# Reordering low-rank products, a recurrence and the first attention item, with a third buffer for residual rows

## The chip, the core and the metric

The kernel runs on one core of a Trainium2 chip. The metric is the device time of one execution in microseconds (us). The engines are TensorE (PE, with PEld for its weight loads), VectorE (DVE), ScalarE (ACT), GpSimd (POOL) and SyncE (SP); SP, ACT and POOL also issue the DMAs. Each engine runs its instructions in order and waits on semaphores. All data is float32, and every matmul is issued as two PE instructions.

## The reference

One layer of a hybrid decoder step on a prompt of 2048 tokens and 8 samples of 4 tokens each (32 more columns, 2080 in all), model width 1024:

```
h = rmsnorm(x);  z = h @ w_in            # columns shared out among four mixers and their gates
A: forgetting attention, 4 heads x 64    # prompt causal; samples over 8192 cached tokens each
B: RWKV-7 recurrence, 4 heads x 64       # w, a from low-rank products: tanh(wd) @ rw_wup, ad @ rw_aup
C: multi-scale causal pooling            D: Conformer convolution
x = x + concat(oA*silu(gA), oB*silu(gB), oC*silu(gC), oD*silu(gD)) @ w_out
y = rmsnorm(x)
```

In the recurrence each token updates a state `s` per head: `s = s*w - (s@kk) (kk*a)^T + v k^T`, `o = s@r`. The output is y for prompt and samples, and the new caches and states.

## The kernel before, in words

**Projection.** The 25 groups of 128 columns of `w_in` are slots 0 to 24, each cut into 5 pieces (`chunk`, 416 token columns, 8 matmuls, accumulated in one PSUM bank). PE runs the slots in order; ACT evicts each piece (line 1513) in the same order and stores a full slot to DRAM. The banks 0 to 4 are used in turn, so PE may be about four pieces ahead of ACT. Smaller products are written by hand between the slots: the key norms (`key_norm`, line 887) behind each piece of slot 18, the twenty low-rank products (`loras`, line 929) behind slot 18. These use banks 5 to 7, so PE is at most three products ahead of the sigmoids with which ACT reads them (the loop behind slot 18, through the helper line 1540). In ACT's queue slot 18's evictions are mixed with a logarithm and an exponential for every key norm, then come the twenty sigmoids, then slot 19.

**Products of the recurrence.** From line 1954 DVE works on two halves. It hands differences to ACT for exponentials (`decay`) which ACT's queue holds behind slot 19 and the first pieces of slot 20, and again behind slots 21 and 22; POOL stores the products (line 808). SP waits for those stores, then loads the samples' state (line 518), the rows of the samples' values (line 520), the value weights, masks, and `aux` (line 525).

**Samples' recurrence.** PE's `sample_step` 0 stands before the last piece of slot 23, steps 1 to 4 between the value rows that follow (`value_rows`, line 942). On DVE the conversion of the page indices stands first (lines 1980 to 1983; it waits for `aux`), then the value rows are scaled (line 1997), then come four operations for each of the four steps (lines 2004 to 2008).

**Slot 24 and attention.** Then the cumulated log forget factors are made: SP writes them to DRAM (line 561) and reads them back, spread over all partitions (line 563, the decay rows). Attention goes over 32 items (16 blocks of 128 queries, 2 pairs of heads). For an item PE makes scores (line 1037), DVE adds decays and takes the maximum (`diagonal` line 2042, `row_max` lines 2059 and 2065, `negate` line 2079), ACT takes the exponential (`soft`, line 1540), PE transposes (line 832), ACT copies (line 1659), PE multiplies with the values (line 1062), and DVE scales and gates (`scale_rows` line 2084, `finish` lines 2090 and 2091). On DVE each turn of the loop handles the maxima of item j+1 and the gating of item j-1. The queries of the samples (`decode_queries`, lines 2111 and 2118) stand behind j = 1; the eight scans over the cached log forget factors (`forget_sums`, lines 2105 and 2107) behind the j in `SUMS_AT`, the first two at j = 3 and 11. SP stores item j's gated rows when it is finished and then loads the gate of item j+3 (`gate_store`, lines 550 and 543). Ahead of item 2's store it issues the first sixteen pages of cached keys (`key_pages`, line 576).

**Output stage.** The prompt's 16 row blocks T are taken in pairs p = T/2, with seven products a pair (q = 0 to 6, line 1117) into rows of x that were loaded beforehand. DVE adds each product to its row (`product_added`, line 2406); the first addition of a pair waits for the row's load. ACT and DVE normalise a row (lines 1771 and 2342), SP stores it and then loads row block T+2 into the buffer that came free (`rows_done`, lines 662 and 674). Between the products PE multiplies 64 tiles of gathered V rows for the samples' attention; POOL gathers them into four buffers (line 732).

Of the kernel before, what the change touches and what calls it, by code (L numbers as in the profile page):

```python
# [11 lines left out]
P = 128  # L12
# [74 lines left out]
def build(nc, I, O):  # L87
    ctx = ExitStack()
    with ctx:
# [19 lines left out]
        ones_ln = sb("ones_ln", [P, P])  # L109
        ones_head = sb("ones_head", [P, P])  # L110
# [140 lines left out]
        def probs_of(j, h):  # L251

            return rows_[0][h][:, SEQ // 2:SEQ] if j % 2 and j < TT else rows_[j % 2][h]
# [68 lines left out]
        def part(base, off, *shape):  # L322
# [4 lines left out]
            if len(shape) == 2:  # L327
# [64 lines left out]
        SUMS_AT = (3, 11, 15, 19, 21, 23, 25, 27)  # L392
# [29 lines left out]
        gf_s, same_row = area(7232, 256), area(7488, SMP)  # L422
# [5 lines left out]
                 [lora[:, 0, :], pwo[:, 0, :], area(7520, 256), pw_diag[:, :, :].rearrange("p t x -> p (t x)")]]  # L428
        s_high = [[zst[:, n // 2, 1312 + n % 2 * 512:1568 + n % 2 * 512] for n in range(4)],
                  [lora[:, 1, :], pwo[:, 1, :], area(7776, 256), smp[:, :, :, :].rearrange("p m t x -> p (m t x)")[:, 0:2 * P]]]  # L430
# [40 lines left out]
        first_of = [4 + min(60, 2 * h) for h in range(33)]  # L471

# [16 lines left out]
        def _(sp):  # L489
# [164 lines left out]
            for u in range(2):  # L654
                sp.dma_start(zst[:, u, 0:D_MODEL], xp[u * P:(u + 1) * P, :]).then_inc(kvt_in[u], 16)
            sp.wait_ge(mixb_ready, 2 * CHUNKS)
            sp.dma_start(gf[:, :], I['final_norm_g'].unsqueeze(0).to_broadcast([P, D_MODEL])).then_inc(pids_in, 16)
# [171 lines left out]
        def _(pe):  # L829
# [160 lines left out]

            for c in range(CHUNKS):
# [6 lines left out]
            for n in range(2, N_SLOTS):  # L998
                for c in range(CHUNKS):
                    if n == 23 and c == 4:  # L1000
                        sample_step(0)
                    chunk(n, c)
                    if n == 18:
                        key_norm(2 * c)
                        key_norm(2 * c + 1)
# [8 lines left out]
                if n == 18:  # L1014
                    loras()
# [13 lines left out]

            def scores(j, c):  # L1030
                i, pr = ITEMS[j]
                b, w = first_block[j] + c, width(j, c)
                if b >= 2:
                    pe.wait_ge(s_read, b - 1)
                for h in range(2):
                    hs = slice(h * 64, h * 64 + 64)
# [1488 lines left out]
```

## Time and profile before

| | |
|---|---|
| median of 3 runs | 1678.84 us (1678.12 to 1682.17) |
| the profiled execution's own time | 1684.84 us |
| its span, first to last instruction | 1683.0 us |
| PE busy | 1613.9 us (96%) |
| DVE busy | 807.5 us (48%) |
| ACT busy | 484.7 us (29%) |
| mean granted PE clock | 0.994 of full speed |

Times in the rows are from the span's start. A row of the timeline gives start, duration, engine, line, operation, output <- inputs, count, and in brackets how long the engine was idle before and what ended that. A matmul's end is modelled, so a busy PE need not be at its peak pace. The profiled execution takes 6.0 us more than the median of the runs.

### The profile page before, as it was taken

What the parts mean: (1) busy time and instruction counts of PE and PEld (TensorE: products, weight loads), DVE (VectorE), ACT (ScalarE), POOL (GpSimd) and SP (SyncE); (2) the same over time, 40 slices, a digit from 0 to 9 for tenths busy, and PEclk for the clock granted to TensorE, in tenths of its full rate; (3) what the DMA queues carried; (4) which work ended last, traced back from release to release, by engine and by line L of the source; (5) the groups of instructions that cost most, each with busy time, mean ns of one, the idle gap of its engine ahead of it and who ended that gap; (6) DMA issues with size and microseconds to landing.
All of it is one profiled execution on the core that took longest, in us unless ns stands there. A gap on an engine that the chain in (4) does not pass through costs nothing.

```text
span 1683.0 us, 32590 instructions
## 1 busy us (share of the span) xinstructions
PE 1613.9 (96%) x13510; PEld 968.3 (58%) x13510; DVE 807.5 (48%) x1782; ACT 484.7 (29%) x944; POOL 127.2 (8%) x166
## 2 busy tenths in 40 slices
PE   6999999999999989999989999998999899999998
PEld 3555555555555545558745666668787755444443
DVE  5560299964212242533057676644555548333333
ACT  5301100001106452410236565553232363000001
POOL 1100100002100000000000000000000003212220
PEclk9999999999999999999999999999999999999999
DMA  7233331236531314581256546667675459999883
GB/s 262 77 126 107 113 109 64 76 135 192 172 96 64 140 63 191 202 285 57 90 173 193 150 138 187 179 197 226 205 224 168 164 226 331 363 345 347 318 309 138
DMA packets 150797, 302.87 MB, mean 180 GB/s; under 512 B 16725, under 2 KB 121381, under 8 KB 132278
## 3 DMA queue, kind: packets, MB, share of 16 engines
q1 hardware_dynamic: 128714, 155.65, 29.2%
q0 software_dynamic: 17280, 117.18, 19.5%
q10 hardware_dynamic: 4656, 27.96, 4.1%
q8 instruction: 107, 1.75, 0.4%
q14 instruction: 40, 0.33, 0.1%
HBM read 237.88 MB, written 65.10 MB: 180 GB/s over the span
## 4 chain that ended last, share of the span: by engine, by line
PE 85%; ACT 5%; DVE 4%; DMA 4%; issue 2%; SPq 0%; ACTq 0%; DVEq 0%
PE psum L861 38%; PE psum L1117 22%; PE psum L832 5%; PE psum L1062 4%; PE psum L1076 4%; PE psum L942 4%; PE psum L1037 4%; PE psum L887 2%; ACT big L1540 2%; PE psum L1422 2%; DMA zst<-in_x_prompt 1%; DMA big<-in_aux 1%; DMA big<-in_xT 1%; PE psum L1325 1%; ACT L1540 1%
## 5 line engine op out<-in xcount | busy, mean ns | idle before, releaser
L861 PE MATMUL psum<-big,wbuf 128*128 128x416 f32 x1920 | 676.0, 514 | 12.6 <-DVE big L1788 11.0
L861 PEld LDWEIGHTS psum<-big,wbuf 128*128 128x128 f32 x1920 | 365.7, 191 | 317.5 <-issue 301.3
L1117 PE MATMUL psum<-big 64*64 64x64 f32 (+3 forms) x5456 | 262.4, 270 | 16.5 <-issue 10.6
L1117 PEld LDWEIGHTS psum<-big 64*64 64x64 f32 (+2 forms) x5456 | 179.6, 131 | 105.5 <-issue 80.8
L1513 ACT ACTIVATE zst<-psum 128x416 f32<-128x416 f32 x123 | 63.0, 516 | 532.9 <-PE psum L861 532.8
L1882 DVE SCALAR_TENSOR_TENSOR big<-big,pars 128x2048 f32<-128x2048 f32 x120 | 148.2, 1298 | 1.1
L732 POOL DMA_INDIRECT big<-in_cache_v,pidx x64 | 70.2, 1096 | 686.4 <-PE psum L1076 468.1
L1771 ACT ACTIVATE big<-zst 128x1024 f32<-128x1024 f32 x16 | 16.9, 1057 | 249.1 <-DVE zst L2406 212.0
L832 PE MATMUL psum<-ident,big 128*128 128x128 f32 (+1 forms) x556 | 78.6, 280 | 8.1 <-ACT big L1692 3.3
L2406 DVE TENSOR_TENSOR zst<-zst,psum 128x512 f32<-128x512 f32 x49 | 33.7, 688 | 106.6 <-PE psum L1117 76.0
L1062 PE MATMUL psum<-wbuf,big 128*64 128x128 f32 x544 | 76.7, 281 | 0.6 <-ACT big L1659 0.3
L1062 PE MATMUL psum<-big 128*64 128x128 f32 x544 | 76.8, 281 | 0.0
L832 PEld LDWEIGHTS psum<-ident,big 128*128 128x128 f32 (+1 forms) x556 | 60.7, 145 | 27.6 <-issue 13.1
L1062 PEld LDWEIGHTS psum<-wbuf,big 128*64 128x64 f32 x544 | 57.6, 137 | 28.5 <-issue 24.4
L2059 DVE CUSTOM_DVE_ANT_0 big<-psum,big 128x512 f32<-128x512 f32 (+3 forms) x92 | 50.3, 583 | 46.7 <-PE psum L1037 46.4
L1037 PE MATMUL psum<-big 64*128 64x512 f32 (+3 forms) x320 | 72.0, 561 | 0.6 <-ACT zst L1513 0.6
L1659 ACT COPY wbuf<-psum 128x512 f32<-128x512 f32 (+3 forms) x80 | 41.6, 520 | 92.3 <-PE psum L832 91.6
L1117 PE MATMUL psum<-wbuf 64*64 64x64 f32 (+1 forms) x1280 | 57.7, 224 | 3.6 <-issue 3.6
L942 PE MATMUL psum<-big 128*128 128x260 f32 (+1 forms) x272 | 61.0, 384 | 0.0
L1540 ACT ACTIVATE big<-big 128x416 f32<-128x416 f32 (+4 forms) x78 | 59.4, 817 | 4.2 <-DMA big<-in_xT 2.8
L1076 PE MATMUL psum<-big,lora 128*32 128x256 f32 x864 | 56.1, 384 | 2.2 <-issue 1.6
L1062 PEld LDWEIGHTS psum<-big 128*64 128x64 f32 x544 | 57.6, 137 | 0.0
(309 smaller groups left out, 1692.1 us busy)
## 6 DMA issues: line engine op xcount, KB each, us to landing
big<-in_k_pages SPq DMA_DIRECT2D x432, 128.0 KB, 2.3
zT<-zst ACTq DMA_DIRECT2D x25, 1040.0 KB, 6.1
wbuf<-in_w_slots SPq DMA_DIRECT2D x24, 512.0 KB, 4.1
big<-zT POOLq DMA_DIRECT2D x11, 1024.0 KB, 5.7
zst<-in_k_pages SPq DMA_DIRECT2D x80, 128.0 KB, 2.9
rwS<-big POOLq DMA_DIRECT2D x8, 1024.0 KB, 4.2
big<-rwS SPq DMA_DIRECT2D x8, 1024.0 KB, 5.8
zst<-in_x_prompt SPq DMA_DIRECT2D x16, 512.0 KB
```

The source lines that it names most:

```text
L732: g.indirect_dma_start(out=dst, out_offset=None, in_=cache, in_offset=bass.IndirectOffsetOnAxis(ap=idx, axis=0)).then_inc(s, 16)
L832: return nc.tensor.transpose(out, in_, ident[0:k, 0:k])
L861: last = nc.tensor.matmul(psum[:, m % CHUNKS, 0:CW], w[:, k, :], x, start=(k == 0), stop=(k == KT - 1))
L942: last = nc.tensor.matmul(psum[0:r, n % CHUNKS, 0:VF], hT[:, k, n * P:n * P + r], wvf[:, k, :], start=(k == 0), stop=(k == KT - 1))
L1037: last = nc.tensor.matmul(psum[:, 2 * (b % 2) + h, 0:w], kq[hs, 1, pr, i * P:(i + 1) * P], kq[hs, 0, pr, c * 512:c * 512 + w], start=True, ...
L1062: last = nc.tensor.matmul(psum[h * 64:h * 64 + 64, 6 + j % 2, 0:P], vtok[:, k, (2 * pr + h) * 64:(2 * pr + h + 1) * 64], probsT[h][:, k * ...
L1076: last = nc.tensor.matmul(psum[32 * ct:32 * ct + 32, bank, 0:256].rearrange("p (i c) -> p i c", i=2), qbd[:, pr, b * 32:(b + 1) * 32], pag ...
L1117: return nc.tensor.matmul(out, l, r, start=start, stop=stop, skip_group_check=True)
L1513: nc.scalar.activation(zst[:, u, c * CW:(c + 1) * CW], psum[:, m % CHUNKS, 0:CW], f, scale=0.125 if n in (QA, QA + 1) else 1.0).then_inc(z ...
L1540: nc.scalar.activation(out, in_, f, **kw).then_inc(s, 1)
L1882: last = v.scalar_tensor_tensor(out, in_, w, out, ALU.mult, ALU.add)
L2059: ins = v.tensor_tensor_reduce(row[:, 0:m], bank[:, 0:m], decays(c)[:, 2 * pr + h, 0:m], 1.0, 0.0, ALU.add, ALU.max, mxs[:, j % 2, h, c:c ...
```

## The change

There are four parts.

1. `loras()` moves on PE from behind slot 18 to behind the first piece of slot 19. ACT's order stays.
2. On DVE the conversion of the page indices, with its wait for `aux`, moves from ahead of the samples' recurrence to behind it.
3. `scores(0, 0)` moves on PE ahead of the last piece of slot 24 (with a wait for the first two pieces' eviction and for queries and keys). On ACT item 0's two exponentials move ahead of the eviction of that piece; item 0's probabilities get places of their own. On DVE `decode_queries` and the first two `forget_sums` move ahead of the wait for the decay rows.
4. The rows of x get a third buffer, `x_third`, so that a row block is loaded when row block T-3 is done, not T-2. Row block 2 is loaded ahead of the output stage. To make room, some small buffers move (`ones_both`, `gf_s`, `same_row`, two buffers of row sums).

```
+        def x_row(T):
+            return x_third if T % 3 == 2 else zst[:, T % 3, 0:D_MODEL]
+        row_in = [(kvt_in[0], 0), (kvt_in[1], 0), (x_in[2], X_SEEN[2] + 16 * 5)]
...
+            def row_load(T):
+                sp.dma_start(x_row(T), xp[T * P:(T + 1) * P, :]).then_inc(row_in[T % 3][0], 16)
+            for T in range(2):
+                row_load(T)
             sp.wait_ge(mixb_ready, 2 * CHUNKS)
+            row_load(2)
...
                 y_out(yp[T * P:(T + 1) * P, :], T % 2)
-                if T + 2 < TT:
-                    sp.dma_start(zst[:, T % 2, 0:D_MODEL], xp[(T + 2) * P:(T + 3) * P, :]).then_inc(kvt_in[T % 2], 16)
+                if T + 3 < TT:
+                    row_load(T + 3)
...
+                    if n == N_SLOTS - 1 and c == CHUNKS - 1:
+                        pe.wait_ge(z_evac, 5 * N_SLOTS - 5)
+                        pe.wait_ge(kq_in, 64)
+                        scores(0, 0)
                     chunk(n, c)
+                    if n == 19 and c == 0:
+                        loras()
...
-                if n == 18:
-                    loras()
...
-            scores(0, 0)
             for j in range(len(ITEMS)):
...
-            slot(24)
+            for c in range(CHUNKS - 1):
+                chunk(24, c)
+            for h in range(2):
+                soft(0, h)
+            chunk(24, CHUNKS - 1)
...
-            for h in range(2):
-                soft(0, h)
...
-            dve.wait_ge(rows_in, 16 * 6)
-            ch.link(v.tensor_copy(pidf[:, :], pidx[:, :]))
-            ch.link(v.tensor_scalar(pidf[:, :], pidf[:, :], float(RT), flip_of, ALU.mult, ALU.add))
-            v.tensor_copy(pidx[:, :], pidf[:, :]).then_inc(idx_ready, 1)
...
             v.tensor_copy(o_smp[:, :, :], psum[:, 7, 0:2 * SMP].rearrange("p (t x) -> p t x", t=2)).then_inc(s_done, 1)
+            dve.wait_ge(rows_in, 16 * 6)
+            ch.link(v.tensor_copy(pidf[:, :], pidx[:, :]))
+            ch.link(v.tensor_scalar(pidf[:, :], pidf[:, :], float(RT), flip_of, ALU.mult, ALU.add))
+            v.tensor_copy(pidx[:, :], pidf[:, :]).then_inc(idx_ready, 1)
...
+            dve.wait_ge(a_in, 64)
+            decode_queries()
+            forget_sums(0)
+            forget_sums(1)
             dve.wait_ge(ck_in[0], 16)
...
-                    if j == 1:
-                        decode_queries()
                     if j in SUMS_AT:
-                        forget_sums(SUMS_AT.index(j))
+                        forget_sums(2 + SUMS_AT.index(j))
```

## Rows read from the trace of the kernel before

**Rows 1.** The page: the chain by engine, and the projection's group.
```profile
PE 85%; ACT 5%; DVE 4%; DMA 4%; issue 2%; SPq 0%; ACTq 0%; DVEq 0%
...
L861 PE MATMUL psum<-big,wbuf 128*128 128x416 f32 x1920 | 676.0, 514 | 12.6 <-DVE big L1788 11.0
```
**Rows 2.** PE's waits over the span: who for whom, us in total, times, longest.
```profile
PE psum L929 <- ACT big L1540: 3.6, 1, 3.6
...
PE psum L1117 <- DVE zst L2406: 3.0, 2, 2.0
```
**Rows 3.** Timeline at the low-rank products; last, a window: busy us, then PE's clock.
```profile
594.39 1.56 PE L887 MATMUL psum<-big,ones_head 128*128 128x416 f32 x4
...
602.05 11.92 PE L929 MATMUL psum<-big,lora 64*128 64x416 f32 x34 [3.65 <-ACT big L1540]
...
608.53 6.09 ACT L1540 ACTIVATE big<-psum,pars 128x416 f32<-128x416 f32 x11 [0.25 <-PE psum L929]
...
613.91 8.30 PE L861 MATMUL psum<-big,wbuf 128*128 128x416 f32 x23
...
604.00:606.00 2.00, 2.00 (x7) 1.11 (x5) 0.00 (x0) 1.56 (x3) 0.00 (x0) 0.50 0.00 0
```
**Rows 4.** Timeline of DVE in the products of the recurrence.
```profile
646.29 2.29 DVE L1967 TENSOR_TENSOR big<-big 128x2048 f32<-128x2048 f32 x1 [12.03 <-ACT big L1540]
```
**Rows 5.** Timeline at the samples' recurrence, and line 520's loads: issues and landing.
```profile
747.62 0.20 DVE L1981 CAST pidf<-pidx 128x64 f32<-128x64 int32 x1 [29.14 <-DMA big<-in_aux]
...
757.85 2.08 PE L967 MATMUL psum<-big,smp 64*64 64x64 f32 x64 [1.58 <-DVE big L2008]
...
L520 SPq DMA_DIRECT2D big<-zsD x2: 493/570/647, 727.0 to 727.5; - x2
...
DMA to landing us min/median/max: 12.4/14.5/16.6
```
**Rows 6.** The chain that ended last, early attention: start, us, what.
```profile
869.20 0.50 DVE lora L2111
...
870.94 0.44 DVE big L2042
...
876.60 2.31 DVE big L2107
878.93 0.44 DVE big L2042
```
**Rows 7.** Timeline of the first attention items, all engines.
```profile
858.80 0.43 DVE L2042 TENSOR_TENSOR big<-big 128x256 f32<-128x256 f32 x1 [11.18 <-DMA big<-ncD]
...
863.24 1.28 ACT L1540 ACT_TABLE_LOAD   x1 [0.39 <-ACT zst L1513]
...
866.00 0.40 ACT L1540 ACTIVATE big<-big,nb 128x128 f32<-128x128 f32 x1
...
875.70 8.12 SPq L576 DMA_DIRECT2D big<-in_k_pages  x16
...
887.13 0.29 DVE L2090 TENSOR_TENSOR pars<-psum,pars 128x128 f32<-128x128 f32 x1 [0.24 <-DMA pars<-zT]
```
**Rows 8.** Timeline of DVE, output stage: the addition q = 5 of pairs 3 to 6.
```profile
1533.87 0.69 DVE L2406 TENSOR_TENSOR zst<-zst,psum 128x512 f32<-128x512 f32 x1 [1.33 <-PE psum L1117]
...
1568.38 0.69 DVE L2406 TENSOR_TENSOR zst<-zst,psum 128x512 f32<-128x512 f32 x1 [1.34 <-PE psum L1117]
...
1601.65 0.69 DVE L2406 TENSOR_TENSOR zst<-zst,psum 128x512 f32<-128x512 f32 x1 [1.33 <-PE psum L1117]
...
1638.70 0.69 DVE L2406 TENSOR_TENSOR zst<-zst,psum 128x512 f32<-128x512 f32 x1 [1.34 <-PE psum L1117]
```
**Rows 9.** Windows: busy us of PE, PEld, DVE, ACT, POOL; clock, DMA share, GB/s.
```profile
1437.38:1475.00 37.62, 37.62 (x229) 16.79 (x229) 13.94 (x33) 3.85 (x8) 9.43 (x10) 1.00 0.95 363
...
1620.00:1622.00 2.00, 2.00 (x4) 0.96 (x3) 0.00 (x0) 0.00 (x0) 0.00 (x0) 0.52 1.02 424
```

More of the change, by code:

```diff
@@ L108, in build @@
         ident = sb("ident", [P, P])
-        ones_ln = sb("ones_ln", [P, P])
-        ones_head = sb("ones_head", [P, P])
+        ones_both = sb("ones_both", [P, 2 * P])
+        ones_ln, ones_head = ones_both[:, 0:P], ones_both[:, P:2 * P]
         pw_diag = sb("pw_diag", [P, 2, P])
@@ L251, in probs_of @@
         def probs_of(j, h):
+            if j == 0:
+                return area(h * T_ALL, P)
             return rows_[0][h][:, SEQ // 2:SEQ] if j % 2 and j < TT else rows_[j % 2][h]
@@ L421, in build @@
         yb = area(5184, 2, D_MODEL)
-        gf_s, same_row = area(7232, 256), area(7488, SMP)
+        gf_s, same_row = sb("gf_s", [P, 256])[:, :], sb("same_row", [P, SMP])[:, :]
+        x_third = area(7232, D_MODEL)
         x_s = area(HT + 17192, 256)
@@ L989, in turn_forget, with scores @@
                 last.then_inc(f_tr, 1)
+            def scores(j, c):
+                i, pr = ITEMS[j]
+                b, w = first_block[j] + c, width(j, c)
+                if b >= 2:
+                    pe.wait_ge(s_read, b - 1)
+                for h in range(2):
+                    hs = slice(h * 64, h * 64 + 64)
+                    last = nc.tensor.matmul(psum[:, 2 * (b % 2) + h, 0:w], kq[hs, 1, pr, i * P:(i + 1) * P], kq[hs, 0, pr, c * 512:c * 512 + w],
+                                            start=True, stop=True)
+                last.then_inc(s_mm, 1)
             for c in range(CHUNKS):
@@ L1028, in _ @@
             pe.wait_ge(a_in, 64)
[L1030 to L1034, printed above, removed]
-                for h in range(2):
-                    hs = slice(h * 64, h * 64 + 64)
-                    last = nc.tensor.matmul(psum[:, 2 * (b % 2) + h, 0:w], kq[hs, 1, pr, i * P:(i + 1) * P], kq[hs, 0, pr, c * 512:c * 512 + w],
-                                            start=True, stop=True)
-                last.then_inc(s_mm, 1)
             def turn(j, c):
@@ L1651, in soft @@
                 a_(probs_of(j, h)[:, 0:n], probs_of(j, h)[:, 0:n], ACT.Exp, p_ready, bias=nb[:, j % 2, h:h + 1], accum_out=lsum[:, j % 2, h:h + 1])
+            for c in range(CHUNKS - 1):
+                chunk(24, c)
+            for h in range(2):
+                soft(0, h)
+            chunk(24, CHUNKS - 1)
             def turned(j, c):
@@ L1770, in norm @@
                     act.wait_ge(kv_stored[u], 16 * (T // 2))
-                nc.scalar.activation(yb[:, u, 0:w], zst[:, u, 0:w] if T < TT else x_s, ACT.Square, scale=D_MODEL ** -0.5,
+                nc.scalar.activation(yb[:, u, 0:w], x_row(T) if T < TT else x_s, ACT.Square, scale=D_MODEL ** -0.5,
                                      accum_out=ss[:, u:u + 1]).then_inc(sq_done, 1)
@@ L2333, in residual @@
                 dve.wait_ge(D['y_mm'], D0['y_mm'] + T + 1)
-                dve.wait_ge(kvt_in[u], 16 * (T // 2 + 1))
-                row = zst[:, u, 0:D_MODEL]
+                dve.wait_ge(row_in[T % 3][0], row_in[T % 3][1] + 16 * (T // 3 + 1))
+                row = x_row(T)
                 v.tensor_tensor(row, row, psum[:, 2 * u:2 * u + 2, :].rearrange("p a b -> p (a b)"), ALU.add).then_inc(D['y_sum'], 1)
@@ L2404, in product_added @@
                 u, o = ((0, 0), (0, 0), (0, 1), (1, 1), (1, 1), (0, 1), (1, 0))[q]
-                row = zst[:, u, o * 512:(o + 1) * 512]
+                row = x_row(T + u)[:, o * 512:(o + 1) * 512]
                 v.tensor_tensor(row, row, psum[:, y_bank(p, q), :], ALU.add).then_inc(D['y_sum'], 1)
```

13 lines of the change are left out of this document (5 added, 8 removed).

## Prediction

> **What bounds the kernel now.** I read the page's chain of waits first: TensorE (PE) holds 85% of it [rows 1]. So a term counts only where PE itself stands still, or where another engine sets PE's pace. The next view is the list of PE's waits over the span [rows 2]. Two of its lines lie where the diff edits: the low-rank products waiting for ScalarE (ACT), 3.6 us in one piece, and the output stage waiting for its additions on VectorE (DVE), 3.0 us in two pieces. A wait of 1.58 in the samples' recurrence is the third place [rows 5]. A fourth hardly shows as a wait: at the start of attention DVE sets the pace, so there the chain must be read in order of time. I then read the timeline of each place.
>
> **A, the low-rank products.** Before, PE ends the last key norm at 595.95 (594.39 + 1.56), then waits 3.65 us at line 929 and takes up the next projection slot only at 613.91 [rows 3]. ACT is busy with logarithms and exponentials and then with twenty sigmoids, whose last eleven took 6.09 us, 0.555 each [rows 3]. PE's clock fell to 0.50, its 1.2 GHz level, after that wait [rows 3], so PE also starved ACT between sigmoids. After, the first piece of slot 19 (16 instructions; 676.0 / 1920 x 16 = 5.6 us [rows 1]) fills 595.95 to 601.6. Its bank was emptied during slot 18 and its weights were loaded before. The products then start at 601.6 and, by my estimate, the first sigmoid at 602.2; with PE at full clock ACT sets the pace, 20 x 0.555 = 11.1, until 613.3. Before, the last one ended at 608.53 + 6.09 = 614.62, which is 0.71 after PE took up slot 19. So PE begins the second piece at 612.6; before, that was 613.91 + 5.6 = 619.5. Gain 6.9 us: 5.6 is the piece that fills idle time, 1.3 the sigmoids that no longer starve.
>
> Does DVE's product chain hold it back? DVE starts only 1.3 earlier. But its step at line 1967 waited 12.03 us for an exponential that ACT issues only behind slot 19 [rows 4]. That exponential moves with PE by 6.9, so 12.03 - (6.9 - 1.3) = 6.4 us of slack stay. What follows, the stores on POOL's queue and the loads on SP's included, hangs on PE's slots and moves as one. Ends: 5.0 (the clock falls during the products too, and the 1.3 and some more go), and 6.9, since ACT's own pace is reached.
>
> **B, the samples' recurrence.** DVE stood 29.14 us until the load of `aux` had landed, only to convert page indices at 747.62, and PE's second step at 757.85 waited 1.58 for the recurrence behind them [rows 5]. The rows that the recurrence needs were issued from 727.0 to 727.5 and landed at most 16.6 us later, by 744.1 [rows 5]. It can start 3.5 us earlier, more than the 1.58: gain 1.6. The three index instructions move behind the recurrence, where DVE waits for the value rows; only POOL's gathers need them, in the output stage: nothing. Ends 0.5 and 1.6.
>
> **C, the first attention item.** Item 0's two score products go ahead of PE's last projection piece: moved, not added, zero. Its softmax goes ahead of that piece's eviction on ACT; the eviction is queued behind it, and PE waits for the eviction. Before, the exponentials' table was loaded at 863.24 in 1.28 us beside another wait, and item 1's softmax began at 866.00 [rows 7]. After, ACT loads it once in the shadow of the last piece, then the eviction's table there too, then the first again, behind item 0's two copies: by my estimate these end at 864.7, and item 1's softmax starts at 866.0 as before. So that move alone buys nothing for item 1. The page ScalarE: Activation LUTs of the Trainium skill (What ACT_TABLE_LOAD costs) gives a switch 1.28 us and a drain of 1.38; at 863.24 nothing of a drain can be told from the wait that follows, and by the page C would be 1.4 smaller.
>
> Third, the decode queries and two of the eight scans move into the 11.18 us in which DVE waited for the decay rows at 858.80 [rows 7]. The queries took 870.94 - 869.20 = 1.74, a scan 878.93 - 876.60 = 2.33 [rows 6]; together 1.74 + 2 x 2.33 = 6.4, which the 11.18 covers. Were that cover gone, what sticks out would delay item 0. In their old places both stand on the chain itself [rows 6]. DVE then gates item 1 earlier by 1.74 and by about 1.2 for the maxima and scales of item 0 that are already done: 3.0. The scan's 2.33 does not follow. SP stores item 1's gate, then issues sixteen key pages (875.70, 8.12 us) before it loads item 5's gate, and DVE at 887.13 had just waited for that load [rows 7]. SP moves by the 3.0 only, so DVE meets a new wait of some 2.3 there. By about 895 PE sets the pace, and the 3.0 stays. Ends: 0 (item 1's softmax late, PE's clock low after the longer wait) and 5.4 (the pages issue quicker).
>
> **D, the third row buffer.** The additions that mark a pair (one row a pair in [rows 8]) stand 33.27 us apart where nothing stalls (1568.38 to 1601.65), 34.51 in the pair before and 37.05 in the pair after. Of the 3.8 extra there, 2.0 is the longest wait [rows 2]; the rest is the clock at 0.52 just behind it [rows 9]. The last pair waited 3.0 - 2.0 = 1.0 [rows 2]. Sum: 1.2 + 3.8 + 1.0 = 6.0. Each is a wait for an x row that is asked for when its buffer comes free, a few us ahead. With three buffers a pair's first row is asked for a whole pair ahead, its second at the end of the pair before. The bytes are the same; one more load stands in SP's queue ahead of the final gain vector, covered by the first two projections. Late rows vary between executions, so for the runs I take the two ordinary stalls (2.2) and half of the worst (1.9): 4.1. Ends 0 and 6.0.
>
> **Sum.** In the profiled execution 6.9 + 1.6 + 3.0 + 6.0 = 17.5: 1684.84 becomes 1667.3. That execution lies 6.0 above the runs' median of 1678.84, and D is the part that may be larger in it. For the runs: 6.9 + 1.6 + 3.0 + 4.1 = 15.6, so 1678.84 - 15.6 = 1663.2 us.
>
> **Rivals.**
> 1. *The product chain gives A back* (0.12). DVE starts only 1.3 earlier; if it, and not PE's slots, sets the loads before the recurrence, A is 1.3: sum 10.0, 1668.8 us. For it: the chain is long. Against: the wait of 12.03.
> 2. *The output stage is limited by its transfers* (0.17). Then a row asked for earlier only delays a gather of V, and D is 0: sum 11.5, 1667.3 us. For it: the DMA share of 0.95 over a pair [rows 9]. Against: that pair, at 363 GB/s, had no stall, and PE never waited for V. The page DMA: Bandwidth & Descriptors of the Trainium skill (Specifications) names about 358 GB/s as a core's limit on device memory, which is this rival's rule; the row is already 1% over it, so the limit, if it is one, is near.
> 3. *The early item does nothing* (0.13). The change then doesn't do what its name says: the reloaded table and SP's queue eat all of C. Sum 12.6, 1666.2 us.
> 4. *Slower: PE stays at 1.2 GHz in early attention* (0.03). The new wait at item 5 and the emptier stretch ahead of it let the clock fall, and it stays down while PE sets the pace. Each us of PE work then costs another; it decides from 16 us of such work on, and with 20 the time is 1683. For it: the clock fell behind the waits at line 929 [rows 3] and in the output stage [rows 9]. Against: from 613.91 on PE ran 8.30 / 23 = 0.36 an instruction, full pace again [rows 3].
>
> **How the numbers follow.** The forecast has 0.55; it and rivals 1 to 3 (0.42) all lie more than 0.3%, or 5 us, below the median, which is about what a measurement can tell from no change. I leave 0.04 for two of them together with a bad draw of runs. Faster 0.93, same 0.04, slower 0.03. Low end: 17.5 plus 2.4 (C's upper end) gives 1658.9, less the 0.7 by which the fastest run lies below the median: 1658. High end: A 5.0, B 1.6, C 0.5 and D 1.0 give 8.1 and 1670.7; rivals 1 to 3 lie below it. I set 1658 to 1670.
>
> **What would show it.** Right: slot 19's first piece directly behind the key norms and no 3.65 wait at line 929; line 1967 still waiting for ACT; no wait at line 967; DVE waiting 2 us or more for a gate load at item 5; pairs of 33.3 us throughout and no wait at line 1117 for row additions. Wrong: a wait of PE for gathered V, the last eviction of the projection late behind the softmax, or line 1967 no longer waiting for ACT.

## The result, and the profile after

| | before | after |
|---|---|---|
| median of 22 runs each | 1682.26 us (1678.12 to 1686.81) | 1672.97 us (1669.24 to 1681.69) |
| ratio of the runs, 95% interval | | 0.9943 [0.9932, 0.9954] |
| the profiled execution's own time | 1684.84 us | 1670.63 us |
| its span | 1683.0 us | 1668.8 us |

The change is faster by 1682.26 x 0.0057 = 9.6 us (7.7 to 11.4), where 15.6 were forecast; 1672.97 lies above the range. Two things stand between 1663.2 and 1672.97: by the medians the gain is 1682.26 - 1672.97 = 9.3, so 6.3 us of the forecast gain are missing, and the three runs shown of before lay 3.4 us lower than its 22. The two profiled executions differ by 14.2 us, which is more than the runs do: the one of before was among its slower, the one of after among its faster.

In the view of PE's waits of the changed kernel the 3.6 at the low-rank products [rows 2], the 1.58 in the recurrence [rows 5] and the 3.0 for row additions [rows 2] are gone. One new wait stands at the low-rank products (who for whom, us in total, times, longest):

```profile
PE psum L943 <- ACT big L1557: 1.3, 1, 1.3
```

**A.** The timeline of the changed kernel from slot 19's first piece to the samples' first step (answers to [rows 3, 4]):

```profile
595.75 5.75 PE L875 MATMUL psum<-big,wbuf 128*128 128x416 f32 x16
...
602.47 1.28 ACT L1557 ACT_TABLE_LOAD   x1 [2.43 <-PE psum L943]
603.77 11.08 ACT L1557 ACTIVATE big<-psum,pars 128x416 f32<-128x416 f32 x20
...
604.43 9.77 PE L943 MATMUL psum<-big,lora 64*128 64x416 f32 x34 [1.34 <-ACT big L1557]
614.13 6.20 PE L875 MATMUL psum<-big,wbuf 128*128 128x416 f32 x17
...
640.92 2.29 DVE L1986 TENSOR_TENSOR big<-big 128x2048 f32<-128x2048 f32 x1 [6.44 <-ACT big L1557]
...
743.04 2.08 PE L981 MATMUL psum<-big,smp 64*64 64x64 f32 x64
```

The piece stands directly behind the key norms, as forecast, and the sigmoids run back to back, 20 in 11.08. But a load of 1.28, which brings ScalarE (ACT) the table of the sigmoid, stands between the first product and the first sigmoid, and PE, whose products go round three banks, waits 1.34 for it. Before, the same load ran directly behind ACT's last exponential, and PE, whose first three products had started at 596.77, waited for it as part of its 3.65 (profile of before, these lines and the samples' first step):

```profile
599.09 0.99 ACT L1540 ACTIVATE big<-big 128x416 f32<-128x416 f32 x2
600.10 1.28 ACT L1540 ACT_TABLE_LOAD   x1
601.39 1.60 ACT L1540 ACTIVATE big<-psum,pars 128x416 f32<-128x416 f32 x3
...
748.40 2.08 PE L967 MATMUL psum<-big,smp 64*64 64x64 f32 x64
```

In the change PE takes up the second piece at 614.13, not 612.6: A is 619.5 - 614.13 = 5.4. DVE's step still waits for ACT, 6.44 where the prediction worked out 6.4, and the samples' first step moves from 748.40 to 743.04, by the same 5.4.

**B.** The samples' second step and the first value rows, PE's timeline:

```profile
750.84 2.08 PE L981 MATMUL psum<-big,smp 64*64 64x64 f32 x64
...
754.66 7.31 PE L956 MATMUL psum<-big 128*128 128x260 f32 x32
```

PE waits for nothing here; the second step was at 757.85 [rows 5] and has moved by 7.0, 1.65 more than the first. B is what was forecast.

**C.** Early attention, all engines (answers to [rows 7]):

```profile
855.93 0.37 SPq L574 DMA_DIRECT2D big<-ncD  x1
...
860.70 0.68 SPq L552 DMA_DIRECT2D pars<-zT  x1
...
866.21 8.96 SPq L585 DMA_DIRECT2D big<-in_k_pages  x16
...
871.48 0.29 DVE L2108 TENSOR_TENSOR pars<-psum,pars 128x128 f32<-128x128 f32 x1 [1.75 <-DMA pars<-zT]
...
875.86 1.28 POOL L832 DMA_DIRECT2D out_vE<-big  x1 [157.56 <-DVE pars L2109]
...
885.47 0.29 DVE L2108 TENSOR_TENSOR pars<-psum,pars 128x128 f32<-128x128 f32 x1 [0.54 <-DMA pars<-zT]
```

DVE waits 1.75 for the gate of item 3, whose load was issued at 860.70, behind the 3 MB load of the cache keys at 855.93. A second, shorter wait of 0.54 is for the gate of item 7. The predicted wait was for item 5's gate, for which DVE does not wait here.

**D.** The addition q = 2 (one in each pair) of three pairs of the output stage (compare [rows 8]):

```profile
1443.79 0.69 DVE L2426 TENSOR_TENSOR big<-big,psum 128x512 f32<-128x512 f32 x1 [4.81 <-PE psum L1134]
...
1477.06 0.69 DVE L2426 TENSOR_TENSOR zst<-zst,psum 128x512 f32<-128x512 f32 x1 [4.81 <-PE psum L1134]
...
1510.33 0.69 DVE L2426 TENSOR_TENSOR zst<-zst,psum 128x512 f32<-128x512 f32 x1 [4.81 <-PE psum L1134]
```

They stand 33.27 apart, in all seven pairs. Against the profile of before the stage is shorter by 6.2, close to the prediction's 6.0 for that execution.

### The profile page after: what moved, and what is told of

It reads as the page before. It is cut to its first block, busy times and chain, and to the rows that moved or that the text cites. A ratio compares the mean times of both kernels' runs of the same rounds, so it can differ in the third digit from the quotient of the medians.

```text
span 1668.8 us, 32594 instructions
## 1 busy us (share of the span) xinstructions
PE 1612.8 (97%) x13510; PEld 967.5 (58%) x13510; DVE 806.7 (48%) x1782; ACT 487.3 (29%) x946; POOL 127.0 (8%) x166
## 3 DMA queue, kind: packets, MB, share of 16 engines
q8 instruction: 107, 1.75, 0.4%
## 4 chain that ended last, share of the span: by engine, by line
PE 78%; DVE 12%; ACT 4%; DMA 4%; issue 2%; SPq 1%; ACTq 0%; DVEq 0%
PE psum L875 29%; PE psum L1134 24%; DVE big L1901 9%; PE psum L846 5%; PE psum L956 4%; PE psum L1094 4%; PE psum L1012 4%; PE psum L1080 3%; PE psum L901 2%; PE psum L1439 2%; ACT big L1557 2%; DMA pars<-zT 1%; DMA big<-in_xT 1%; PE psum L1342 1%; PE psum L943 1%
## 5 line engine op out<-in xcount | busy, mean ns | idle before, releaser
L1134 PE MATMUL psum<-big 64*64 64x64 f32 (+4 forms) x5440 | 256.0, 269 | 14.1 <-issue 7.4
L1790 ACT ACTIVATE big<-zst 128x1024 f32<-128x1024 f32 x11 | 11.6, 1058 | 158.3 <-DVE zst L2426 121.1
L956 PEld LDWEIGHTS psum<-big 128*128 128x128 f32 (+1 forms) x272 | 49.7, 184 | 9.6 <-issue 0.3
```

What stands on the lines that cost most here:

```text
L956: last = nc.tensor.matmul(psum[0:r, n % CHUNKS, 0:VF], hT[:, k, n * P:n * P + r], wvf[:, k, :], start=(k == 0), stop=(k == KT - 1))
L1134: return nc.tensor.matmul(out, l, r, start=start, stop=stop, skip_group_check=True)
```

## The experiments

Sixteen runs, of fifteen kernels. To set their profiles side by side, each instruction of DVE and ACT was taken against the same instruction in the first profile of before; the median shift around a time says how far ahead (-) the kernel then is. The table has the differences of that shift from stage to stage, in us: **A** from 590 to 700 us of before's span, **B** from 745 to 840, **C** from 840 to 950, the long stretch behind it to 1440, and the output stage from 1440 to 1670.

| kernel | A | B | C | to 1440 | output |
|---|---|---|---|---|---|
| before, second profile | -0.88 | +1.68 | +0.01 | +3.21 | -3.90 |
| A alone | -5.32 | 0 | -0.29 | +1.92 | -3.24 |
| B alone | +0.21 | +0.03 | -0.31 | -2.31 | -4.39 |
| C alone | -0.57 | 0 | -2.64 | +1.34 | -3.96 |
| D alone | +0.08 | 0 | -0.04 | -0.07 | -6.16 |
| A, B and C | -4.17 | -1.65 | -1.85 | +1.59 | -4.54 |
| **the change** | -5.33 | -1.65 | -1.49 | +0.46 | -6.16 |
| the change, second profile | -4.07 | -1.65 | -1.73 | +5.17 | -6.16 |
| late item | -5.32 | -1.65 | +1.39 | +3.81 | -6.16 |
| gates early | -4.14 | -1.66 | +2.28 | +8.12 | -6.16 |
| keys split | -4.08 | -1.66 | +1.79 | +8.49 | -6.16 |
| table repair | -6.66 | -1.65 | -2.56 | +1.77 | -6.15 |
| table repair, second profile | -6.66 | +0.03 | -1.86 | +5.22 | -6.16 |
| keys split, table repair | -6.65 | -1.65 | +1.72 | +3.47 | -6.16 |
| the same, pages in halves | -6.66 | -1.66 | +1.37 | +2.81 | -6.15 |
| the same, V late | -6.66 | -1.65 | -4.45 | +0.79 | -6.16 |
| table repair, V late | -6.65 | +0.03 | -2.58 | +2.15 | -6.16 |

Column B, the output stage with three buffers, and A with the repair of the table load take one or two values each, whatever else the kernel has. Column C varies more, and the stretch to 1440 most: there two profiles of one kernel differ by 3 to 5. Some of the gain may be given back there: the mean is +3.7 over the twelve profiles with A, B and C, and +0.7 over the six others, the first profile of before (0) among them. Part of it goes with PE's clock. Between 1100 and 1300 it fell to 0.50 three or four times in the profiles with 5.17, 5.22, 8.12 and 8.49, and at most twice in the others (-2.31 to +3.81). Why it fell more often there is not shown.

### One part at a time

**A alone**: `loras()` moved behind slot 19's first piece.

```diff
                     chunk(n, c)
+                    if n == 19 and c == 0:
+                        loras()
...
-                if n == 18:
-                    loras()
```

> The kernel before with the low-rank products alone moved behind the first piece of slot 19. My theory from the two profiles: A is worth 5.4 us, since the sigmoids' table load, hidden before, now stands between the products and the first sigmoid (1.3 us of the 6.9 predicted). Ratio about 0.9968, and in the profile the samples' first step near 743.0 in place of 748.4, with a table load right in front of the sigmoids. Rival: the 5.4 is lost again at the recurrence, where DVE still stands behind the page indices that wait for the auxiliary load; then less than 2 us is left at the value rows. If the prediction was right about ScalarE and something else in the change brought the table load to light, 6.9.

1675.06 us against 1681.45, ratio 0.9967 [0.9953, 0.9981]: 5.5 us. In its profile the samples' first step:

```profile
742.84 2.08 PE L967 MATMUL psum<-big,smp 64*64 64x64 f32 x64
```

A is the 5.4 of the theory, and it stays: nothing is lost at the recurrence, although the page indices still stand in front of it.

**B alone**: the three index instructions moved behind the recurrence.

> The kernel before with the conversion of the page indices alone moved behind the samples' recurrence. My theory: 1.6 us (ratio about 0.999), the wait of TensorE's second step gone, nothing else moved: too little for the runs to tell from no change, so the profile decides by the start of the value rows relative to the samples' first step. Rival: it gains nothing, since the recurrence's rows themselves land as late as the auxiliary load; then the wait of 1.58 stays.

1681.02 us, ratio 1.0003 [0.9990, 1.0016]. In its profile the second step has no wait, and starts 1.50 us ahead of [rows 5]. But during the last value rows PE's clock fell. Two windows before and in the fall (busy us of PE, PEld, DVE, ACT, POOL; then PE's clock, DMA share, GB/s):

```profile
790.00:792.00 2.00, 2.00 (x56) 1.96 (x55) 0.31 (x2) 0.04 (x1) 0.00 (x0) 1.00 0.00 0
793.00:796.00 3.00, 3.00 (x9) 2.29 (x8) 0.00 (x0) 0.00 (x0) 0.00 (x0) 0.50 0.62 178
```

PE went on at 0.50, its 1.2 GHz level, behind the samples' small products, and the gain was gone. The fall is not B's doing: it is there in three of the table's profiles with B (in column B they have +0.03 in place of -1.65) and in the second profile of before (+1.68), so it costs 1.7 each time, and it is absent in the others. B is 1.65 in the profile, and a fall of the clock that takes it away comes in some executions of either kernel. In the runs B alone doesn't show.

**C alone**: the early first item, queries and scans.

> The kernel before with the early first attention item, the early decode queries and the two early scans alone. My theory from the profile after: 1.5 us net (ratio about 0.999), since DVE meets a new wait of about 1.8 for the gate of item 3, which lands late behind the 3 MB load of the cache keys on SP's queue. Rival one: alone, without A and B, the 3.0 predicted is reached, because the loads stand 7 us differently against TensorE; then no wait for a gate before item 5. Rival two: nothing or a loss, TensorE at half clock for longer.

1681.00 us, ratio 0.9997 [0.9982, 1.0011]: the runs show nothing. In the profile C is -2.64, although the wait for item 3's gate is there too:

```profile
878.63 0.29 DVE L2097 TENSOR_TENSOR pars<-psum,pars 128x128 f32<-128x128 f32 x1 [1.52 <-DMA pars<-zT]
```

Rival one is wrong about the cause (the wait appears without A and B) and nearly right about the size. What the runs lose against that profile was not found in it.

**D alone**: the third buffer.

> The kernel before with the third buffer for the rows of x alone. Prediction: 4.1 us in the runs (ratio about 0.9976), 6.0 in a profile that has the long stall of before. My theory now: the stalls in the output stage go in every run, but most runs of before hold less of them than the profiled one, so that the runs show 2 to 4. Rival: all of the 6.2 that the two profiles show (0.9963). Rival: nothing, the output stage being bound by its transfers, in which case pairs of projections stand more than 33.3 us apart here.

1679.48 us, ratio 0.9998 [0.9982, 1.0013]. First and last start of the additions in its profile (the line's view; two tiles):

```profile
L2418 DVE TENSOR_TENSOR zst<-zst,psum x31: 680/689/690, 1457.7 to 1668.3; 128x512 f32<-128x512 f32 x31
L2418 DVE TENSOR_TENSOR big<-big,psum x18: 679/689/690, 1442.7 to 1664.6; 128x512 f32<-128x512 f32 x18
```

The stage takes 1668.3 - 1442.7 = 225.6 from first to last start, against 1674.7 - 1443.7 = 231.0 in the first profile of before. The transfers don't bind it. How much the runs gain, these do not say: up to 3 us by the interval.

### How large D is in an ordinary run

**A, B and C without D**, and **before, a second profile**.

> The changed kernel with only two buffers for the rows of x: the parts A, B and C without D. My theory: in the profiles of the kernels without the third buffer the output stage varies (first to last addition 231.0 us in the profile of before, 227.1 to 227.8 in the three single-part kernels, 225.6 with the buffer), so D is worth about 2 us in an ordinary run and the 6.0 of my sum came from an unusually late row: this kernel about 2 us over the changed one, at 1675 (ratio to before 0.9955). Rival: 5 to 6 us over it (0.998), D as I summed it from the profile. Second rival: nothing, D was not part of the gain (0.9943).

> The kernel before, a second profile. Theory: the same up to attention within 0.5 us; the output stage 227 to 228 us from first to last addition in place of 231.0, and one or more falls of the clock in the decode stage between 1100 and 1300 us, which the first profile did not have. Rival: it repeats the first profile, stalls and all; then the 6.0 for the third buffer was no unusual draw.

Without D: 1676.57 us, ratio 0.9966 [0.9948, 0.9984]; both 2 and 5.6 us lie within that. The second profile of before decides it:

```profile
L2406 DVE TENSOR_TENSOR zst<-zst,psum x49: 680/689/690, 1448.0 to 1675.2; 128x512 f32<-128x512 f32 x49
```

1675.2 - 1448.0 = 227.2. The column "output" has five kernels with two buffers beside the first profile of before: -3.24, -4.39, -3.96, -4.54, -3.90, mean -4.0. With three buffers it is -6.16 or -6.15 every time. Against those five D is 2.2 us (1.6 to 2.9); the 6.0 belonged to one execution with one very late row. With that execution counted in, the mean of six is 2.8. Nor is the 2.2 made of two stalls in an ordinary execution. In the second profile of before the additions q = 2 stand 34.01, 33.27, 33.62, 33.98, 33.47 and 33.53 apart, so that 2.3 is spread over five pairs; three of these additions:

```profile
1523.49 0.69 DVE L2406 TENSOR_TENSOR zst<-zst,psum 128x512 f32<-128x512 f32 x1 [3.22 <-PE psum L1117]
...
1557.11 0.69 DVE L2406 TENSOR_TENSOR zst<-zst,psum 128x512 f32<-128x512 f32 x1 [3.00 <-PE psum L1117]
...
1591.09 0.69 DVE L2406 TENSOR_TENSOR zst<-zst,psum 128x512 f32<-128x512 f32 x1 [3.00 <-PE psum L1117]
```

The other half of what was expected of the second profile fell: the clock does not fall between 1100 and 1300, and yet 3.2 us are lost by 1440. The only group of PE's waits that grew there stands for nothing that the profile shows. From 1200 to 1300 us, first profile, then second:

```profile
PE psum L1117 <- issue: 3.7, 6, 1.8
```

```profile
PE psum L1117 <- issue: 7.9, 7, 2.5
```

What these 4.2 us are is left open.

### The table load

**Table repair**, made on the changed kernel: ACT's first sigmoid had two waits in front of it, for the small readings and for the products. The first moves to a place where it has long been met.

```diff
                 for n in (2 * m, 2 * m + 1):
+                    if n == 9:
+                        act.wait_ge(small_read, reads_through(29))
                     act.wait_ge(kinv_ready, 4 * m + n % 2 + 1)
...
             n = 0
-            act.wait_ge(small_read, reads_through(29))
```

> The changed kernel with ScalarE's wait for the small readings moved ahead of the last exponential of slot 18, where it is already met, so that one wait alone stands in front of the first sigmoid. My theory: with one wait the sigmoids' table is loaded ahead of it, as at 588.14 and 863.24, and not behind it; the 1.3 us that A lost return: samples' first step near 741.7 in place of 743.0, 1.3 us in the runs (ratio to before 0.9935). Rival: the load stands behind the wait whatever the number of waits, and nothing changes. Second rival: the sigmoids start earlier, but DVE's products set the pace behind them and under 0.5 is left at the samples' step.

1671.23 us, ratio 0.9932 [0.9908, 0.9957]. Timeline at the products:

```profile
600.20 1.28 ACT L1557 ACT_TABLE_LOAD   x1
...
601.57 11.43 PE L943 MATMUL psum<-big,lora 64*128 64x416 f32 x40
602.57 11.07 ACT L1557 ACTIVATE big<-psum,pars 128x416 f32<-128x416 f32 x20 [1.09 <-PE psum L943]
```

The load is back ahead of the wait, PE runs its twenty products (forty instructions) in one piece, and A is 6.66, close to the 6.9 predicted. With two waits in front of the sigmoid the load stood behind them, with one it ran ahead: that is what these two kernels show. That the number of waits decides, and not which of the two was moved, is a reading that no other run here tests.

> The table repair again, beside the others. Theory: 1.3 us under the changed kernel, 11 to 12 under the kernel before (ratio 0.9932); its samples' first step 6.5 to 6.7 us ahead of the kernel before, the clock whole during the low-rank products. Rival: the clock falls there in this kernel too, and the first step is 5.3 ahead.

1674.03 us, ratio 0.9942 [0.9922, 0.9963]; A is 6.66 again. The runs can't tell the repair from the change: what it is worth is shown by the profiles alone.

**The change, a second profile.**

> The changed kernel again, to see what in its profile differs from one execution to the next. My theory: up to the samples' first step it differs only by whether the clock falls for 3.41 us during the low-rank products (1.2 us), in early attention by which gate is late and how long the clock is at 0.50 (up to 4 us), in the decode stage by about 2 us, and not at all in the output stage (pairs of 33.27 us in every profile). Rival: the variation lies in the output stage, and then pairs above 33.3 us show up here in spite of the third buffer.

1671.77 us, ratio 0.9927 [0.9910, 0.9944]. Here A is 4.1: PE waits the same 1.34 for the table, and then its clock falls. The window from 606 to 609 us, first profile of the change, then second (columns as above):

```profile
606.00:609.00 3.00, 3.00 (x13) 1.72 (x12) 0.00 (x0) 2.89 (x7) 0.00 (x0) 1.00 0.00 0
```

```profile
606.00:609.00 3.00, 3.00 (x10) 1.91 (x8) 0.00 (x0) 2.26 (x5) 0.00 (x0) 0.55 0.00 0
```

At 0.55 PE makes 10 matmul instructions where it made 13, and ACT starves, busy 2.26 for 2.89. Of the seven profiles with the exposed load four lost these 1.2 us (the column A: -4.1 in place of -5.3); of the six with the repair none did. In the five profiles without part A the clock fell there every time. The output stage is the same to 0.01 us, so the rival fell.

### Where C's gain goes

**Late item**: the change, with item 0's scores and softmax back behind the last slot; queries and scans stay early.

> The changed kernel with the first item's scores and softmax back behind the last projection slot; the decode queries and two scans stay early. My prediction said that the early item by itself buys nothing, since the exponentials' table is loaded again behind item 0's two copies. By that, item 9's row maxima stand in the profile where they stand in the changed kernel, within 0.5 us, and the runs do not tell the two apart. Rival: the early item carries all of C and this kernel is 1.5 us slower. Second rival: it costs, because it starts a longer stretch at half clock (6.83 us in place of 3.41), and this kernel is 1 us faster.

1675.34 us, ratio 0.9952 [0.9933, 0.9970], not to be told from the change. At 880 us its C is -2.91, against -2.01 in the change, so up to there the early item buys nothing, as predicted. Then it loses 4.3 within some 20 us; the longest wait in them is for item 6's gate:

```profile
884.26 0.29 DVE L2103 TENSOR_TENSOR pars<-psum,pars 128x128 f32<-128x128 f32 x1 [2.59 <-DMA pars<-zT]
```

The expected 0.5 did not hold at 900. Whether that loss belongs to the item's place or to the gates' luck in this execution was not told apart.

**Gates early**: gates 3, 4 and 5 loaded before the cache keys.

```diff
-            for j in range(3):
+            for j in range(4):
                 gate_load(j)
...
-                if j + 3 < len(ITEMS):
+                if 6 <= j + 3 < len(ITEMS):
                     gate_load(j + 3)
...
+            sp.wait_ge(kq_in, 64)
+            sp.wait_ge(ck_in[0], 16)
+            for j in (4, 5):
+                gate_load(j)
             sp.wait_ge(z_mm, 5 * N_SLOTS)
             sp.dma_start(ck_rest
```

> The changed kernel with the loads of the gates of items 3, 4 and 5 moved ahead of the 3 MB load of the cache keys on SP's queue. My theory: the wait of 1.75 us for item 3's gate is a queueing delay behind that load and vanishes; the stretch where TensorE sets the pace begins 1 to 1.75 us earlier (ratio to before 0.9935). Rival: item 3's softmax or the low clock takes the wait's place and under 0.3 us is left. Second rival: the wait only moves to the gates of items 6 to 8, still loaded behind the key pages, and nothing is left.

1674.91 us, ratio 0.9953 [0.9937, 0.9968]. Item 3's wait is gone and C is -5.60 at 880, but item 6's gate is later than any before:

```profile
885.78 0.29 DVE L2112 TENSOR_TENSOR pars<-psum,pars 128x128 f32<-128x128 f32 x1 [6.92 <-DMA pars<-zT]
```

C ends at +2.28: the second rival was right. The profiled execution, 1683.21, was the slowest of this kernel's twelve, and the runs can't tell the kernel from the change.

**Keys split**: the cache keys in three loads of 1 MB.

```diff
-            sp.dma_start(ck_rest, ncD[:, 512:SEQ] ...
+            cache_keys(1)
...
                 gate_store(j)
+                if j in (6, 10):
+                    sp.wait_ge(ck_in[1], 4 * j - 8)
+                    cache_keys(j // 4 + 1)
```

> The changed kernel with the 3 MB load of the cache keys cut into three loads of 1 MB, the second and third issued behind the gate stores of items 6 and 10, each some items ahead of its first reader (items 16 and 24). My theory: the waits for gates are a queueing delay behind bulk loads on SP's queue; with two thirds of the load out of the way item 3's gate lands within 4 us of its issue, the wait of 1.75 is gone, and TensorE's pace is reached 1 to 1.75 us earlier than in the changed kernel's profile, by which C is back near 3. Runs 1 us under the changed kernel. Rival: the key pages, issued behind gate 4, hold gates 5 to 7 up as before (the kernel with the early gates waited 6.92 us for gate 6): then a wait for one of those takes the place and nothing or a loss comes of it. Second rival: the later pieces delay other gates.

> The changed kernel with both mended places: the cache keys in three loads and ScalarE's table load ahead of the wait. If both terms stand, 1.3 plus 1 to 1.75 us under the changed kernel: 11.5 to 12.5 us under the kernel before (ratio 0.9928). If the gates' wait only moves, this equals the table repair alone.

1681.13 us, ratio 0.9980 [0.9966, 0.9993], and with the table repair 1677.54, 0.9973 [0.9956, 0.9990]: slower than the change. SP's key pages, item 5's gate load behind them, and DVE waiting for it:

```profile
867.61 8.52 SPq L588 DMA_DIRECT2D big<-in_k_pages  x16
...
876.65 0.43 SPq L552 DMA_DIRECT2D pars<-zT  x1
...
882.66 0.29 DVE L2114 TENSOR_TENSOR pars<-psum,pars 128x128 f32<-128x128 f32 x1 [5.20 <-DMA pars<-zT]
```

With item 3's wait out of the way DVE meets the wait that was predicted, for item 5's gate behind the key pages; only it is 5.20, not 2.3.

**Pages in halves**, on the kernel above with the table repair: eight key pages ahead of item 2's gate store, eight ahead of item 4's.

> The kernel with the cache keys in three loads and the table repair, and now the first sixteen key pages in two halves: eight ahead of item 2's gate store, eight ahead of item 4's. My theory: item 5's gate was late because its load is issued behind all sixteen pages (8.5 us of SP); with eight it is issued 4 us earlier, and the wait of 5.20 falls to 1 or less. C is then 2.5 to 3 and the profile 2 us or more under the table repair at 900 us. Rival: the transfers themselves are the queue; then item 5's or 7's gate is as late as before and the time is that of the kernel with the three loads.

1674.98 us, ratio 0.9945 [0.9928, 0.9961]. Item 5's gate, issued at 870.04, is in time; item 7's is not:

```profile
885.87 0.29 DVE L2117 TENSOR_TENSOR pars<-psum,pars 128x128 f32<-128x128 f32 x1 [4.18 <-DMA pars<-zT]
```

On the wait the rival was right: whichever gate is next in these four profiles (late item, gates early, keys split, this one), it lands between 882 and 886. The time is not that of the three loads: the ratio is 0.9945 against 0.9973, though the intervals overlap. In that stretch POOL's store of V, 2176 KB, is under way (issued at 875.86 in the change).

**V late**: the same kernel, with that store released by item 19's output.

```diff
-            pool.wait_ge(o_read, 5)
+            pool.wait_ge(o_read, 20)
             pool.dma_start(O['vE'], vtok[:, :, 0:256])
```

> The kernel with the cache keys in three loads, the key pages in halves and the table repair, and now POOL's store of V (2176 KB) held back until item 19's output in place of item 4's. My theory: that store takes the DMA engines from 876 to 884 us, and the gate loads land behind it; without it no gate is waited for by more than 1 us before item 9, C is 3 to 4 (item 9's maxima 11 to 12 us ahead of the kernel before), and the profile 2 us or more under the table repair at 900. Rival: the bound is elsewhere (key pages), and a wait of 2 us or more for a gate stays. Second rival: the store held back disturbs the later items, and what is won at 900 is lost by 1100.

> The table repair with POOL's store of V held back in the same way, and nothing else changed. My theory: item 3's wait for its gate stays (1.5 to 3.3 us, behind the 3 MB load), the wait at item 7 goes; 0 to 0.5 us under the table repair at 900. Rival: all gates behind the third come in time, DVE has caught up by item 9 and it equals the kernel above.

1670.53 us, ratio 0.9930 [0.9910, 0.9951], span of the profile 1664.7. DVE waits for no gate at all. The window from 880 to 884 us, the kernel with the store in its place first, then this one (columns as above):

```profile
880.00:884.00 4.00, 1.84 (x23) 1.42 (x19) 1.69 (x8) 2.11 (x6) 0.00 (x0) 1.00 1.03 319
```

```profile
880.00:884.00 4.00, 3.47 (x45) 2.45 (x43) 2.68 (x16) 2.37 (x7) 0.00 (x0) 1.00 0.39 102
```

The DMA share falls from 1.03 to 0.39, PE is busy 3.47 us in place of 1.84, and C is -4.45, against +1.37 with the store in its place: 5.8 us between two profiles whose kernels differ by one constant. Under the section Issuing engines are not separate DMA queues, the page DMA: Bandwidth & Descriptors of the Trainium skill says that transfers started by different engines run on the same sixteen DMA engines and interleave. These two kernels agree: a store on POOL's queue held up loads on SP's.

With the table repair alone and V late: 1672.50 us, ratio 0.9939 [0.9916, 0.9961]. Item 3's wait is there as before, and C stays at -2.58:

```profile
871.50 0.29 DVE L2109 TENSOR_TENSOR pars<-psum,pars 128x128 f32<-128x128 f32 x1 [1.55 <-DMA pars<-zT]
```

So in these profiles, one of each kernel, three bulk transfers stand in line ahead of the gates, keys, pages and V, and taking one away only lets the next one decide. The kernel with all of them moved has the fastest profile of the study, taken from the fastest of its six runs. By the ratios its runs lie some 2 us below the change's, which the intervals don't tell apart; the change's own second set of runs had 0.9927.

## Why the prediction was wrong

By its own steps, with the measured values from the table:

| term | predicted for the runs | measured |
|---|---|---|
| A | 6.9 | 5.3, or 4.1 where the clock falls |
| B | 1.6 | 1.65 |
| C | 3.0 | 1.5 and 1.7 (1.9 to 2.6 in four other profiles with the same part) |
| D | 4.1 | 2.2 (1.6 to 2.9) |
| sum | 15.6 | 9.4 to 10.9; runs 9.6 (7.7 to 11.4) |

The sign and the four places were right, and rivals 1, 2 and 4 fell. Rival 3 set C to 0; half of C is there.

A and C are taken there against one profile of before; against the mean of the five profiles without the part they are 0.2 and 0.1 smaller. The sum also leaves out the stretch to 1440, so that it meets the runs is no proof of each term. One part at a time the runs show A alone (5.5 us): B, C and D alone have ratios of 1.0003, 0.9997 and 0.9998, with intervals that allow gains of up to 1.7, 3.0 and 3.0 us. B, C and D rest on the profiles.

**A.** The step that failed is "by my estimate, the first sigmoid at 602.2": it started at 603.77. The estimate took ACT as ready when the first product was, but ACT had a table to load. Before, both waits in front of the sigmoid had been met by 600.10, so the load followed the last exponential at once; with the products moved behind the piece, the second wait ends later and the load stands behind it. The table repair shows it: 6.66 with the load ahead. That the clock falls there in some executions was within the lower end, "the clock falls during the products too", and that end of 5.0 was too high by 0.9. The slack of 6.4 at line 1967 was right to 0.04 although both moves that it is the difference of were 1.5 off: the sigmoids ended at 614.85 and not 613.3, the second piece began at 614.13 and not 612.6, and the load delays both.

**B** came as worked out.

**C.** The step that failed is "DVE meets a new wait of some 2.3 there" with "the 3.0 stays": the late gate and what it costs. The mechanism was the right one, a gate load behind SP's other work, but the first gate that is late is item 3's, behind the 3 MB of keys, and not item 5's.

By the shift that the table is made of, directly ahead of item 3's gating C is 3.8 in the change, and 3.8 to 5.6 in the eight profiles that have the keys in one load and the gates in their old places. It is 5.6 in the one where PE's clock had not fallen around 860, and about 4 where it had for longest (as in the change, 0.68 on the mean from 864 to 868). Directly behind the gating it is 2.0 in the change and 2.0 to 2.9 in the eight: the landing of that gate sets it, whatever was won before. The 0.54 for item 7's gate leaves 1.5.

The prediction read the wait that the trace of before already had, 0.24 [rows 7], and looked for its successor there; gates that were in time before, because DVE came later, were not looked at one by one. With no gate late C is 4.45 (V late), more than the 3.0. The other half of C, that the early item alone buys nothing, held up to 880 us.

The prediction weighed a drain beside the table load there. The page ScalarE: Activation LUTs of the Trainium skill (What ACT_TABLE_LOAD costs) gives it 1.38 us in every switch to a different set. The traces here do not agree: in before the exponentials end at 600.08, the load runs from 600.10 to 601.38 and the sigmoids start at 601.39, which leaves no room for it. At 863.24 too, where the prediction could tell nothing of a drain, the load ended at 864.52 and item 0's softmax started at 864.54.

**D.** The working from the profile was right to 0.2 (6.0 against 6.2). The step that failed is the carry-over, "two ordinary stalls (2.2) and half of the worst (1.9)": against the five other profiles with two buffers the buffer is worth 2.2 on the mean, and 2.8 with the first one counted in. That 2.2 is also the sum of the two ordinary stalls is luck, for in the second profile of before it is spread over five pairs, none with more than 0.74; what had no ground was the half of the worst one. Rival 2 fell in three ways: pairs are 33.27 everywhere, the additions wait for PE alone, and the transfers can go faster than its rule allows. In the output stage of before they moved 424 GB/s over 2 us [rows 9], and in the change, in early attention, 419 over 4 us:

```profile
864.00:868.00 4.00, 4.00 (x23) 1.88 (x23) 2.88 (x18) 1.86 (x8) 0.00 (x0) 0.68 1.01 419
```

The page Perfetto Trace Analysis of the Trainium skill (Roofline) has the rule that fits: 358 GB/s is a share, and a core alone may reach about 435.

**The baseline.** 3.4 us of the miss are the median of three runs. With 1682.26 in its place the same sum would have given 1666.7, still 6.3 us too low.

## What to carry to other kernels

A term sized on one profiled execution is worth what that execution was worth: a stall whose size hangs on when a transfer lands should be sized on several profiles, and a rare one weighed by how often it comes. When an engine is to reach a place earlier, list every transfer that it will meet there with its issue and landing times, on all queues, for the wait that comes first need not be the one that the old trace hints at. And an engine is not ready when its input is, if its next instruction needs another table: look where that load will stand once the input comes later. A change of 1 or 2 us did not show in some ten runs here; the profiles that carry it should be more than one.

## What the runs showed of the hardware that was not expected

- A table load of 1.28 us ran ahead of the wait when its instruction had one wait in front of it (600.20, with the repair) and behind the waits when it had two (602.47, in the change), with nothing else changed between the two kernels.
- A gate load of 64 KB, with a median of 2.2 us from issue to landing, took up to 11.0 behind bulk transfers. The view of line 552 in the change:

```profile
DMA to landing us min/median/max: 1.8/2.2/11.0
```

- A store of 2176 KB on POOL's queue delayed loads on SP's; moved by one wait's constant it gave 5.8 us at that place, in one profile of each kernel. With the keys in one load the same move gave nothing there (-2.58 against -2.56 and -1.86).
- PE's clock falls at the same few places (behind the key norms, behind the samples' steps, in early attention), mostly in some executions and not in others, in both kernels. A fall cost 1.2 us (low-rank products) and 1.7 us (value rows) where it could be told apart. With the products in one piece, not stopped for 1.34, it did not fall there in any of six profiles.
